# The feed-forward part of a decoder layer in two phases: seven block products for the first matmul, operand forms through DRAM, then the second matmul

## The chip, the cores and the metric

The kernel is one launch on one core of a Trainium2 chip. The metric is device time in microseconds (us), lower is better. Engines are called as in the profile: PE (TensorE matmuls), PEld (its weight loads), DVE (VectorE), ACT (ScalarE), POOL (GpSimd), SP (which issues DMAs).

## The reference

One decoder layer on 512 tokens of width 2048, all float32. The change touches only the last part, the feed-forward part, whose hidden width is 8192:

```python
h = modulate(rms_norm(x, g_pre_mlp[l]), sh2, sc2)
y = jnp.square(jax.nn.relu(h @ w_ff1[l])) @ w_ff2[l]
x = x + gt2[:, None, :] * rms_norm(y, g_post_mlp[l])
```

W1 (`w_ff1`) is 2048 by 8192, W2 (`w_ff2`) 8192 by 2048: 64 MB each, read once. What comes ahead (adaLN, input projection, recurrence, attention, output projection) is the same in both kernels.

## The kernel before

Every matmul works on float32 data in three terms. An operand is split into a high part (rounded to fp32r, the fast float32 form of PE) and a low part (the rest, also fp32r), and a product is summed in PSUM as hi·lo + lo·hi + hi·hi. So each weight tile needs a rounding copy on ACT (`w_hi`) and a subtraction on DVE (`w_lo`), and each tile product is three matmuls with a weight load of 128 columns each.

The feed-forward part goes through the 8192 hidden columns in 16 chunks of 512. For a chunk, `w1_piece` (L928) makes 16 pieces of 12 matmuls (L939 to L941): 128 columns of W1 are the stationary operand, all 512 tokens of h move. ACT takes the sums through relu and square and makes operand forms of them, with DVE (`operand_total`, `operand_low`). The second matmul of the chunk before runs interleaved with it. `product` (L946) makes it by the Strassen-Winograd scheme: a 2-by-2 block product from seven block products instead of eight, of sums of blocks. Two column groups give 14 products of 12 matmuls (L964 to L966), where the token-side form is stationary and 512 columns of a sum of W2 blocks move. `read_product` (L2005) adds each of them from PSUM to the output sum y2 (`yg` in the rows), 16 additions of 128x1024 a chunk. The weight sums are made by `w2_total` on DVE. The table `W_BEFORE` says how many pieces of the next chunk go ahead of each product; `iteration` (L969) is a loop body for chunks 1 to 14. The last chunk's second matmul is direct (`last_unit`, L1028 to L1030), token tile by token tile, so that normalization and stores of three of the four token tiles run beside it; DVE scales (L2138) and SP stores the fourth.

So a full chunk is 192 matmuls for the first product and 168 for the second, all with 512 moving columns. In all the part has 16·192 + 15·168 + 192 + 1 = 5785, the last one adding y2 in the tail. PE's order is written out by hand, and so are those of ACT, DVE, POOL and SP; each waits on semaphores.

## Time and profile before

| what | value |
|---|---|
| median of 3 runs | 2076.15 us (2076.05 to 2076.89) |
| the profiled execution, span | 2076.6 us |
| PE busy in the span | 2045.0 us (98%) |
| DVE busy | 1599.3 us (77%) |
| ACT busy | 811.7 us (39%) |
| first matmul of the feed-forward part, last one's start | 749.89 us, 2068.52 us |
| HBM read, written | 313.20 MB, 10.52 MB |

The profiled span lies within the runs, 0.45 us over their median. Times in rows are microseconds from the span's start unless marked ns. A matmul's recorded duration overlaps with its successor (they are pipelined), so the time that one takes is read from start to start, not from its duration.

### The profile page before, as it was taken

To read this page: it belongs to the slowest core of one execution; us is meant where nothing else is said; L and a number is where in the kernel's file an instruction comes from. 1 tells how busy PE (TensorE), PEld (TensorE's weight loads), DVE (VectorE), ACT (ScalarE), POOL (GpSimd) and SP (SyncE) were. 2 spreads that over 40 slices of the span, in tenths; PEclk is the share of its full clock that TensorE was granted. 3 is DMA by queue.
4 is the path that set the end of the run, shared out by engine and by line. 5 is a ranking of instruction groups with operands and counts; after the bars stand their busy time and mean duration, and the time that the engine had idled before them with its cause. 6 is when DMAs were issued, how large, how long until landed. Compare 5 with 4: busy or idle time off the path is not lost.

```text
span 2076.6 us, 25311 instructions
## 1 busy us (share of the span) xinstructions
PE 2045.0 (98%) x9099; PEld 1670.2 (80%) x9099; DVE 1599.3 (77%) x1843; ACT 811.7 (39%) x1063; POOL 87.7 (4%) x97
## 2 busy tenths in 40 slices
PE   7999999999999999999999999999999999999998
PEld 5787788888778778888888888888888888888886
DVE  7999897776978787687686786776867867867767
ACT  6434622224543364334243343343342433433433
POOL 1001120000220001000000000000000000000000
PEclk9999999999999999999999999999999999999999
DMA  9986568856347843233332332332333323323335
GB/s 368 391 272 194 194 205 290 298 182 201 128 171 266 274 156 112 92 106 103 106 100 91 112 102 91 119 105 97 101 100 112 101 91 111 101 91 113 107 99 197
DMA packets 181600, 324.58 MB, mean 156 GB/s; under 512 B 12601, under 2 KB 49641, under 8 KB 179233
## 3 DMA queue, kind: packets, MB, share of 16 engines
q1 hardware_dynamic: 173600, 302.08, 44.0%
q0 software_dynamic: 3568, 16.95, 2.2%
q10 hardware_dynamic: 4368, 4.73, 0.7%
q8 instruction: 38, 0.62, 0.1%
q14 instruction: 26, 0.20, 0.0%
HBM read 313.20 MB, written 10.52 MB: 156 GB/s over the span
## 4 chain that ended last, share of the span: by engine, by line
PE 90%; DVE 7%; ACT 1%; issue 1%; DMA 0%; DVEq 0%; ACTq 0%
PE pair L939 11%; PE pair L940 11%; PE pair L941 11%; PE pair L964 9%; PE pair L965 9%; PE pair L966 9%; PE bank L568 5%; PE bank L570 5%; PE bank L569 5%; PE bank L580 3%; PE bank L582 3%; PE bank L581 3%; DVE acc L1581 1%; DVE w_lo L1549 1%; DVE stat L1766 1%
## 5 line engine op out<-in xcount | busy, mean ns | idle before, releaser
L2017 DVE TENSOR_TENSOR yg<-yg,pair 128x1024 f32<-128x1024 f32 x240 | 289.6, 1217 | 283.2 <-PE pair L966 283.2
L939 PE MATMUL pair<-h_hi,w_lo 128*128 128x512 f32 x1020 | 397.3, 390 | 0.0
L940 PE MATMUL pair<-h_lo,w_hi 128*128 128x512 f32 x1020 | 396.8, 389 | 0.0
L941 PE MATMUL pair<-h_hi,w_hi 128*128 128x512 f32 x1020 | 396.8, 389 | 0.0
L964 PE MATMUL pair<-w_hi,op_lo 128*128 128x512 f32 x840 | 328.3, 391 | 0.0
L965 PE MATMUL pair<-w_lo,op_hi 128*128 128x512 f32 x840 | 326.9, 389 | 0.0
L966 PE MATMUL pair<-w_hi,op_hi 128*128 128x512 f32 x840 | 326.9, 389 | 0.0
L1072 ACT ACTIVATE w_hi<-raw 128x1024 fp32r<-128x1024 f32 (+1 forms) x114 | 118.3, 1045 | 270.1 <-DMA raw<-in_w_in_dram 155.2
L939 PEld LDWEIGHTS pair<-h_hi,w_lo 128*128 128x128 f32 x1020 | 191.6, 188 | 39.9 <-issue 0.2
L941 PEld LDWEIGHTS pair<-h_hi,w_hi 128*128 128x128 f32 x1020 | 191.5, 188 | 39.9
L940 PEld LDWEIGHTS pair<-h_lo,w_hi 128*128 128x128 f32 x1020 | 191.5, 188 | 39.4
L1356 ACT ACTIVATE w_hi<-w_raw 128x1024 fp32r<-128x1024 f32 x128 | 135.4, 1058 | 210.8 <-PE pair L941 210.8
L568 PE MATMUL bank<-h_hi,w_lo 128*128 128x512 f32 x496 | 198.0, 399 | 0.2
L570 PE MATMUL bank<-h_hi,w_hi 128*128 128x512 f32 x496 | 193.7, 391 | 0.0
L569 PE MATMUL bank<-h_lo,w_hi 128*128 128x512 f32 x496 | 193.7, 390 | 0.0
L964 PEld LDWEIGHTS pair<-w_hi,op_lo 128*128 128x128 f32 x840 | 157.7, 188 | 36.4 <-DVE op_lo L1984 3.7
L966 PEld LDWEIGHTS pair<-w_hi,op_hi 128*128 128x128 f32 x840 | 157.7, 188 | 33.0
L965 PEld LDWEIGHTS pair<-w_lo,op_hi 128*128 128x128 f32 x840 | 157.7, 188 | 32.2
L1581 DVE SCALAR_TENSOR_TENSOR acc<-raw,cc,acc 128x512 f32<-128x512 f32 x210 | 167.4, 797 | 20.2 <-DMA raw<-in_w_ada_dram 15.1
L1394 ACT ACTIVATE w_hi<-raw 128x1024 fp32r<-128x1024 f32 x120 | 126.5, 1054 | 141.0 <-PE pair L966 141.0
L1549 DVE TENSOR_TENSOR w_lo<-raw,w_hi 128x1024 fp32r<-128x1024 f32 (+1 forms) x114 | 144.0, 1264 | 43.4 <-ACT w_hi L1072 42.1
L1959 DVE TENSOR_TENSOR w_lo<-raw,w_hi 128x1024 fp32r<-128x1024 f32 x120 | 146.5, 1221 | 22.8 <-ACT w_hi L1394 22.8
(295 smaller groups left out, 2803.0 us busy)
## 6 DMA issues: line engine op xcount, KB each, us to landing
raw<-in_w_ada_dram SPq DMA_DIRECT2D x128, 512.0 KB, 4.6
w_raw<-in_w_ff_dram SPq DMA_DIRECT2D x128, 512.0 KB, 3.8
raw<-in_w_ff_dram SPq DMA_DIRECT2D x128, 512.0 KB, 4.4
raw<-in_w_in_dram SPq DMA_DIRECT2D x74, 512.0 KB, 4.7
gst<-in_w_ada_dram SPq DMA_DIRECT2D x64, 512.0 KB, 7.8
raw<-in_w_out_dram SPq DMA_DIRECT2D x32, 512.0 KB, 4.8
x_tok<-in_x_dram SPq DMA_DIRECT2D x4, 1024.0 KB, 8.2
xr<-in_x_dram POOLq DMA_DIRECT2D x4, 1024.0 KB, 7.0
```

The lines of the kernel that those rows point to most:

```text
L568: pe.matmul(b[:, :], lo[:, cols], act_hi[:, kt, :], start=(kt == first), stop=False)
L569: pe.matmul(b[:, :], hi[:, cols], act_lo[:, kt, :], start=False, stop=False)
L570: last = pe.matmul(b[:, :], hi[:, cols], act_hi[:, kt, :], start=False, stop=(kt == n_kt - 1))
L939: pe.matmul(b, lo[:, cols], h_hi[:, kt, :], start=(kt == 0), stop=False)
L940: pe.matmul(b, hi[:, cols], h_lo[:, kt, :], start=False, stop=False)
L941: last = pe.matmul(b, hi[:, cols], h_hi[:, kt, :], start=False, stop=(kt == KT - 1))
L964: pe.matmul(bank[:, tt, :], op_lo[:, i, k, tok], hi, start=(fresh and k == 0), stop=False, skip_group_check=True)
L965: pe.matmul(bank[:, tt, :], op_hi[:, i, k, tok], lo, start=False, stop=False, skip_group_check=True)
L966: last = pe.matmul(bank[:, tt, :], op_hi[:, i, k, tok], hi, start=False, stop=(k == 1), skip_group_check=True)
L1549: dve.tensor_tensor(w_lo[:, s, cells], raw[:, slot, cells], w_hi[:, s, cells].bitcast(F32), ALU.subtract).then_inc(lo_ready, 1)
L1581: ins = dve.scalar_tensor_tensor(a, row, cc[:, 2, k:k + 1], a if k else acc_init[:, :], ALU.mult, ALU.add)
L2017: dve.tensor_tensor(y, y, pairs[2 + (i + r) % 2][:, :, :], ALU.subtract if i == 6 else ALU.add).then_inc(product_read, 1)
```

## The change

The first matmul becomes block products as well, and the two matmuls are no longer interleaved.

1. The first 4 blocks of 256 hidden columns (two of the old chunks, 384 matmuls of 512 columns, units `U_MLP` to `U_A`) stay direct. Beside them DVE and ACT make sums of blocks of h, with high and low parts (`t_sums`, `t_low`), kept in SBUF as `T`.
2. Phase A: for the other 28 blocks, seven products each (`first_product`). A product is 8 tiles of 3 matmuls; the stationary operand is a sum of W1 blocks (`total` on DVE), and a form of h for one token half moves: 256 columns, not 512. In all 28·7·24 = 4704 matmuls of 256 columns. W1 comes in 1 MB tiles (`load_tile`), two per block, in three rotating buffers. Results are collected from PSUM by ACT (`copy_sum`, three per block) and DVE (`add_sum`, three per block), then relu, square, sums, high and low forms for a whole block at a time (`rectify`, `square_u`, `operand_sums`, `operand_high`, `operand_low`), and POOL stores the seven forms to a DRAM scratch, high and low apart (`store_forms`: two DMAs of 0.9 MB a block).
3. Phase B: all of the second matmul in 16 groups, each a block of 1024 hidden rows and half of the columns, with 14 half products of 12 matmuls (`half_product`, 512 columns): 2688 matmuls, and one that adds y2 in the tail. The forms come back from DRAM, 1 MB at a time. Two halves of a product add up in PSUM, and so do two of the seven products, so a group has 7 readings to y2 of 128x1024 where the same work had 16 per chunk before.
4. The direct last chunk is gone: the part ends with the last group's product P4, done token half by token half.
5. Both phases are written out without loops.

The diff, cut to its core:

```diff
-    PRODUCTS = 14
-    W_BEFORE = [1, 1, 1, 1, 1, 1, 1, 1, 1, 1, 2, 2, 2, 0]
...
+    CONV = 16
+    BLOCKS = D_FF // 256
+    FIRST = 4
+    U_A = U_MLP + CONV
+    U_B = U_A + 7 * (BLOCKS - FIRST)
+    GROUPS = 16
+    U_END = U_B + 14 * GROUPS
+    G_LAST = U_END - 14
...
+    KINDS = [(P1, P5, P6, P3, P7, P2, P4)] * (GROUPS - 1) + [(P1, P5, P6, P3, P2, P7, P4)]
...
+    CLOSE_AT = {b: {2: 0, 3: 5, 4: 10, 5: 15}.get(b, 7 * (b - 3)) for b in range(2, BLOCKS)}
...
+            def load_tile(kappa):
+                blk, par = divmod(kappa, 2)
+                cols = slice((FIRST + blk) * 256, (FIRST + blk + 1) * 256)
+                sp.dma_start(k_tile[kappa % 3], w_ff12[:, cols].rearrange("(j e p) n -> e p j n", e=2, p=P)[par]
+                             ).then_inc(tile_in[kappa % 3], 16)
...
+            for n in range(U_MLP, U_A):
+                load(main_pos[n])
+            sp.wait_ge(lo_ready, U_MLP + 14)
+            load_tile(0)
+            sp.wait_ge(t_ready, 8)
+            load_tile(1)
+            sp.wait_ge(lo_ready, U_A)
+            load_tile(2)
+            for kappa in range(3, 2 * (BLOCKS - FIRST)):
+                blk, par = divmod(kappa, 2)
+                if par:
+                    sp.wait_ge(w_sum, 4 * blk)
+                    sp.wait_ge(lo_ready, U_A + 7 * (blk - 1) + 1)
+                else:
+                    sp.wait_ge(lo_ready, U_A + 7 * (blk - 1))
+                load_tile(kappa)
...
-            def iteration(ck, first=False):
-                q = 0
-                for n in range(PRODUCTS):
-                    for _ in range(W_BEFORE[n]):
-                        if q == 0 and not first:
-                            pe.wait_ge(relu_done, of((ck, 1), 2, 0))
-                        w1_piece((ck, 1), q, relu_before={0: 1, 2: 2} if first and q == 0 else {})
-                        q += 1
...
+            def first_product(n):
+                blk, pos = a_unit(n)
+                unit_ready(n)
+                if n == U_A + 1:
+                    pe.wait_ge(t_ready, 8)
+                if pos == P1:
+                    pe.wait_ge(relu_done, {0: 1, 1: 3}.get(blk, blk + 3))
+                elif pos == P5 and blk >= 2:
+                    pe.wait_ge(c_added, 3 * (blk - 2) + 1)
+                elif pos == P6:
+                    pe.wait_ge(c_copied, 3 * blk + 1)
...
+                elif pos == P4:
+                    pe.wait_ge(c_added, 3 * blk + 2)
+                out_ = a_bank(blk, pos)
+                fresh = pos in (P1, P5, P2)
+                for j in range(8):
+                    hi, lo = by_tile(w_hi, n)[:, j, :], by_tile(w_lo, n)[:, j, :]
+                    pe.matmul(out_, lo, moving(pos, j, 0), start=(fresh and j == 0), stop=False, skip_group_check=True)
+                    pe.matmul(out_, hi, moving(pos, j, 1), start=False, stop=False, skip_group_check=True)
+                    last = pe.matmul(out_, hi, moving(pos, j, 0), start=False, stop=(j == 7), skip_group_check=True)
+                last.then_inc(unit_used, 1)
+            for n in range(U_A, U_B):
+                first_product(n)
...
+            def half_product(n, tiles, start=True):
+                g, kind, h = b_unit(n)
+                bank, f = pairs_of(g, kind), OPERAND[kind]
+                fresh = kind in (P1, P5, P2) or (g, kind) == (GROUPS - 1, P4)
                 for k in range(2):
...
+                    hi, lo = w_tile(n % RING, k)
+                    for tt in tiles:
+                        tok = slice(tt * P, (tt + 1) * P)
+                        op_hi, op_lo = op[:, f, 0, 2 * h + k, tok], op[:, f, 1, 2 * h + k, tok]
+                        pe.matmul(bank[:, tt, :], op_lo, hi, start=(start and fresh and h == 0 and k == 0), stop=False, skip_group_check=True)
+                        pe.matmul(bank[:, tt, :], op_hi, lo, start=False, stop=False, skip_group_check=True)
+                        last = pe.matmul(bank[:, tt, :], op_hi, hi, start=False, stop=(h == 1 and k == 1), skip_group_check=True)
+                return last
...
+            def rectify(b):
+                blk = b - FIRST
+                act.wait_ge(unit_used, U_A + 7 * blk + 7)
+                stored_through(act, b - 1)
+                step(act.activation(u_forms[:, 3, :], a_bank(blk, P4), ACT.Relu))
+                act.wait_ge(c_added, 3 * blk + 3)
+                act.activation(u_forms[:, 0:3, :], c_sums[:, blk % 2], ACT.Relu).then_inc(relu_done, 1)
...
+            def operand_high(b):
+                act.wait_ge(u_sum, 4 * b + 4)
+                if b >= 2:
+                    if b > 2:
+                        stored_through(act, b - 1)
+                    act.wait_ge(unit_used, U_A)
+                act.activation(stage_of(b), forms_of(b)[:, 1:8, :], ACT.Copy).then_inc(op_hi_ready, 1)
+            def copy_sum(n):
+                blk, pos = a_unit(n)
+                act.wait_ge(unit_used, n + 1)
+                act.activation(c_sums[:, blk % 2, {P1: 1, P5: 2, P6: 0}[pos], :], a_bank(blk, pos), ACT.Copy).then_inc(c_copied, 1)
...
+            for n in range(U_A, U_END):
+                if U_A < n <= U_B and a_unit(n - 1)[1] in (P1, P5, P6):
+                    copy_sum(n - 1)
+                if n + 3 < U_END:
+                    high(n + 3)
+                for b, at in CLOSE_AT.items():
+                    if n - U_A == at:
+                        (rectify_conv if b < FIRST else rectify)(b)
+                        square_u(b)
+                    elif n - U_A == at + 2:
+                        operand_high(b)
...
+            def total(n):
+                if n < U_B:
+                    blk, pos = a_unit(n)
+                    even, odd = k_tile[2 * blk % 3], k_tile[(2 * blk + 1) % 3]
+                    if pos == P5:
+                        dve.wait_ge(tile_in[2 * blk % 3], tile_count(2 * blk))
+                        dve.wait_ge(tile_in[(2 * blk + 1) % 3], tile_count(2 * blk + 1))
+                        if blk == 0:
+                            stored_through(dve, 1)
+                            dve.wait_ge(gate_stored, 16 * 8)
+                        else:
+                            dve.wait_ge(lo_ready, n - 7 + 2 + 1)
+                        args = a_sum[0], even[:, :, P:2 * P], odd[:, :, P:2 * P], ALU.add
...
+            def add_sum(n):
+                blk, pos = a_unit(n)
+                dve.wait_ge(unit_used, n + 1)
+                dve.wait_ge(c_copied, 3 * blk + {P3: 3, P7: 2, P2: 1}[pos])
+                s = c_sums[:, blk % 2, {P3: 0, P7: 2, P2: 1}[pos], :]
+                dve.tensor_tensor(s, s, a_bank(blk, pos), ALU.add).then_inc(c_added, 1)
...
+            operand_low(1)
+            t_sums(2)
+            low(U_MLP + 12)
+            low(U_MLP + 13)
+            t_low(2)
+            t_sums(3)
+            low(U_MLP + 14)
+            t_low(3)
+            total(U_A + 1)
+            low(U_MLP + 15)
+            low(U_A)
+            total(U_A + 2)
+            low(U_A + 1)
+            total(U_A + 3)
...
+            for n in range(U_A, U_END):
+                if n + 2 < U_END:
+                    low(n + 2)
+                if U_A < n <= U_B and a_unit(n - 1)[1] in (P3, P7, P2):
+                    add_sum(n - 1)
+                if n > U_B and (n - U_B) % 2 == 0:
+                    read_product((n - U_B) // 2 - 1)
+                if made_of_sums(n + 4):
+                    total(n + 4)
+                for b, at in CLOSE_AT.items():
+                    if n - U_A == at + 1:
+                        operand_sums(b)
+                    elif n - U_A == at + 3:
+                        operand_low(b)
...
+            sum_squares(0, 7)
+            sum_squares(1, 8)
+            scale_known(0)
+            finish(0)
+            last = y2[:, 2, y_cols(2, 0, 1)]
+            dve.wait_ge(out_tile, 1)
+            dve.wait_ge(y_read, reads_before(7 * GROUPS - 1))
+            dve.tensor_tensor(last, last, pairs[0][:, 0, :], ALU.add).then_inc(y_read, 1)
+            dve.wait_ge(y_read, reads_before(7 * GROUPS - 1) + 1)
+            gate_piece(gated[:, 0, 0, :], last, y_cols(2, 0, 1))
+            gated_at[2, 1] = gate_piece(gated[:, 0, 1, :], y2[:, 2, y_cols(2, 1, 1)], y_cols(2, 1, 1))
+            gate_piece(gated[:, 1, 1, :], y2[:, 3, y_cols(3, 1, 1)], y_cols(3, 1, 1))
+            scale_known(1)
+            finish(1)
+            sum_squares(2, 11)
+            scale_known(2)
+            finish(2)
+            sum_squares(3, 12)
+            dve.wait_ge(out_tile, 2)
+            gated_at[3, 1] = gate_piece(gated[:, 1, 0, :], pairs[0][:, 1, :], y_cols(3, 0, 1))
+            scale_known(3)
+            finish(3)
...
+            def store_forms(b):
+                K, i = divmod(b, 4)
+                pool.wait_ge(op_hi_ready, b + 1)
+                pool.dma_start(u_scr[K, :, :, 0, i, :], stage_of(b).bitcast(F32)).then_inc(u_stored[b % 2], 16)
+                pool.wait_ge(op_lo_ready, b + 1)
+                pool.dma_start(u_scr[K, :, :, 1, i, :], forms_of(b)[:, 1:8, :]).then_inc(u_stored[b % 2], 16)
```

On PE the interleaved stream becomes a stream of narrow matmuls. Before, at the change from `w1_piece` to `product` in the first chunk (`op_lo`, `op_hi`: forms of the chunk before; `pair`: a PSUM bank pair):

```order
L939 MATMUL pair<-h_hi,w_lo 128x512 [waits relu_done]
L940 MATMUL pair<-h_lo,w_hi 128x512
L941 MATMUL pair<-h_hi,w_hi 128x512
L939 MATMUL pair<-h_hi,w_lo 128x512
L940 MATMUL pair<-h_lo,w_hi 128x512
L941 MATMUL pair<-h_hi,w_hi 128x512
L964 MATMUL pair<-w_hi,op_lo 128x512 [waits op_lo_ready,w2_lo]
L965 MATMUL pair<-w_lo,op_hi 128x512
L966 MATMUL pair<-w_hi,op_hi 128x512
```

In the changed kernel, at the change from product P5 to P6 of the first block of phase A (`T`: forms of h; `bank`: half a bank pair):

```order
L1126 MATMUL bank<-T,w_hi 128x256
L1127 MATMUL bank<-T,w_hi 128x256
L1125 MATMUL bank<-T,w_lo 128x256
L1126 MATMUL bank<-T,w_hi 128x256
L1127 MATMUL bank<-T,w_hi 128x256
L1125 MATMUL bank<-T,w_lo 128x256 [waits c_copied,lo_ready]
L1126 MATMUL bank<-T,w_hi 128x256
L1127 MATMUL bank<-T,w_hi 128x256
L1125 MATMUL bank<-T,w_lo 128x256
L1126 MATMUL bank<-T,w_hi 128x256
```

The three-term pattern and the weight load per matmul stay; the moving operand is half as wide, and one wait per product is on `c_copied`, ACT's copy of an earlier result.

On DVE, the end of the direct blocks and the start of phase A (L2101, L2103, L2111: sums of h and their low parts; L1692: low parts of the last direct W1 units; L2186: `total`, weight sums; L2139: `low` of phase A):

```order
L2103 TENSOR_TENSOR ext<-x1T,ext 128x512 [waits t_sum]
L1692 TENSOR_TENSOR w_lo<-raw,w_hi 128x1024 [waits hi_ready]
L2111 TENSOR_TENSOR T<-ext,T 128x2x2x256 [waits h2_hi_ready]
L2111 TENSOR_TENSOR T<-ext,T 128x2x2x256
L2186 TENSOR_TENSOR rows_base<-raw,ext 128x1024 [waits u_stored1,gate_stored,tile_in1,tile_in0]
L1692 TENSOR_TENSOR w_lo<-raw,w_hi 128x1024 [waits hi_ready]
L2139 TENSOR_TENSOR w_lo<-raw,w_hi 128x1024 [waits hi_ready]
L2186 TENSOR_TENSOR rows_base<-rows_base,raw 128x1024 [waits w_sum]
L2139 TENSOR_TENSOR w_lo<-rows_base,w_hi 128x1024 [waits hi_ready]
L2186 TENSOR_TENSOR rows_base<-ext,rows_base 128x1024 [waits lo_ready,w_sum]
L2139 TENSOR_TENSOR w_lo<-rows_base,w_hi 128x1024 [waits hi_ready]
```

The first weight sum, which waits for two W1 tiles (`tile_in0`, `tile_in1`), stands ahead of the low part of the last direct unit, which PE needs before phase A. On SP, the second of these tiles (`load_tile(1)`) is issued after `t_ready` has reached 8, the last of the sums of h.

On DVE at the end, before (L2122, L2157: readings of the last products with their gate; L2138: scaling, two per token tile):

```order
L2138 SCALAR_TENSOR_TENSOR x1r<-yg,stat,x1r 128x2x512 [waits y2_gated,x1r_in,dve_step]
L2138 SCALAR_TENSOR_TENSOR x1r<-gated,stat,x1r 128x2x512 [waits y2_gated]
L2144 TENSOR_REDUCE stat<-stat 128x1 [waits f_ssq]
L2157 TENSOR_TENSOR gated<-pair,G 128x512 [waits out_tile]
L2130 RECIPROCAL stat<-stat 128x1 [waits fin_std]
L2138 SCALAR_TENSOR_TENSOR x1r<-yg,stat,x1r 128x2x512 [waits y2_gated,x1r_in,dve_step]
L2138 SCALAR_TENSOR_TENSOR x1r<-gated,stat,x1r 128x2x512 [waits y2_gated]
```

and in the changed kernel (L2213: readings of a product to y2; L2267: gate; L2323: scaling, all eight of which stand behind that; nine more rows, for token tiles 2 and 3, follow in the same pattern):

```order
L2213 TENSOR_TENSOR y<-y,pair 128x2x512 [waits y_read,unit_used]
L2213 TENSOR_TENSOR y<-y,pair 128x2x512
L2309 TENSOR_REDUCE stat<-stat 128x1 [waits f_ssq] x2
L2314 RECIPROCAL stat<-stat 128x1 [waits row_root]
L2323 SCALAR_TENSOR_TENSOR x1r_a<-y,stat,x1r_a 128x2x512 [waits y2_gated,x1r_in,dve_step]
L2323 SCALAR_TENSOR_TENSOR x1r_a<-y,stat,x1r_a 128x2x512 [waits y2_gated]
L2333 TENSOR_TENSOR y<-y,pair 128x512 [waits y_read,out_tile]
L2267 TENSOR_TENSOR gated<-y,G 128x512 [waits y_read]
L2267 TENSOR_TENSOR gated<-y,G 128x512 x2
L2314 RECIPROCAL stat<-stat 128x1 [waits row_root]
L2323 SCALAR_TENSOR_TENSOR x1r_a<-y,stat,x1r_a 128x2x512 [waits y2_gated,x1r_in,dve_step]
L2323 SCALAR_TENSOR_TENSOR x1r_a<-y,stat,x1r_a 128x2x512 [waits y2_gated]
```

All token tiles are finished behind the last readings to y2, where before three of four were finished ahead of the last product.

## Rows read from the trace of the kernel before

**Rows 1.** The page: busy time, share, instructions; DMA traffic in 40 slices of the span.

```profile
PE 2045.0 (98%) x9099; PEld 1670.2 (80%) x9099; DVE 1599.3 (77%) x1843; ACT 811.7 (39%) x1063; POOL 87.7 (4%) x97
GB/s 368 391 272 194 194 205 290 298 182 201 128 171 266 274 156 112 92 106 103 106 100 91 112 102 91 119 105 97 101 100 112 101 91 111 101 91 113 107 99 197
```

**Rows 2.** Stretches: length; busy (x) PE, PEld, DVE, ACT, POOL; granted clock; DMA share; GB/s.

```profile
752.40:754.00 1.60, 1.60 (x5) 1.15 (x4) 1.60 (x4) 0.60 (x1) 0.00 (x0) 0.50 0.14 32
796.30:2023.00 1226.70, 1226.70 (x5403) 1012.74 (x5402) 899.35 (x852) 455.62 (x498) 3.55 (x3) 1.00 0.32 103
749.90:2068.90 1319.00, 1319.00 (x5810) 1087.59 (x5810) 972.62 (x948) 499.95 (x570) 10.14 (x7) 1.00 0.32 105
```

**Rows 3.** Waits: who waited for what, us in total, times, longest.

```profile
DVE yg L2017 <- PE pair L966: 283.2, 123, 4.7
ACT w_hi L1394 <- PE pair L966: 308.4, 121, 7.1
```

**Rows 4.** Timeline of PE in the steady part: start, us, engine, line, operation.

```profile
1199.68 0.39 PE L939 MATMUL pair<-h_hi,w_lo 128*128 128x512 f32 x1
...
1202.86 0.39 PE L966 MATMUL pair<-w_hi,op_hi 128*128 128x512 f32 x1
```

**Rows 5.** Timeline of PE just after the part's start.

```profile
752.34 1.91 PE L993 MATMUL pair<-h_hi,w_lo 128*128 128x512 f32 x4
754.04 1.05 PE L915 MATMUL bank<-ident,yg 128*128 128x128 f32 x4
```

**Rows 6.** Timeline of narrow matmuls and their loads, in two earlier stages.

```profile
143.50 0.95 PE L599 MATMUL bank<-ones,acc 128*128 128x1 f32 x8
144.28 0.19 PEld L568 LDWEIGHTS bank<-h_hi,w_lo 128*128 128x128 f32 x1
516.95 1.25 PE L816 MATMUL bank<-ident,LP 128*128 128x128 f32 x10
```

**Rows 7.** Groups by line and shape: out<-in xcount, busy, mean ns, idle before.

```profile
L939 PEld LDWEIGHTS pair<-h_hi,w_lo 128*128 128x128 f32 x1020 | 191.6, 188 | 39.9 <-issue 0.2 <-ACT u_raw L1404 0.2
L744 PE MATMUL bank<-kT,qT 128*128 128x384 f32 x16 | 6.5, 487 | 0.0
L744 PE MATMUL bank<-kT,qT 128*128 128x256 f32 x16 | 4.7, 377 | 0.0
```

**Rows 8.** Groups of DVE and ACT, by line and shape.

```profile
L2017 DVE TENSOR_TENSOR yg<-yg,pair 128x1024 f32<-128x1024 f32 x240 | 289.6, 1217 | 283.2 <-PE pair L966 283.2
L1984 DVE TENSOR_TENSOR op_lo<-u_raw,op_hi 128x512 fp32r<-128x512 f32 x60 | 41.0, 683 | 0.6 <-ACT op_hi L1420 0.6
L1763 DVE SCALAR_TENSOR_TENSOR LP<-nF,bank 128x256 f32<-128x256 f32 x8 | 3.8, 471 | 0.0
L1356 ACT ACTIVATE w_hi<-w_raw 128x1024 fp32r<-128x1024 f32 x128 | 135.4, 1058 | 210.8 <-PE pair L941 210.8
```

**Rows 9.** DMA issues: xcount, KB each, median us from issue to landing.

```profile
raw<-in_w_ff_dram SPq DMA_DIRECT2D x128, 512.0 KB, 4.4
x_scratch<-yg POOLq DMA_DIRECT2D x4, 1024.0 KB, 4.4
out_dram<-x1r SPq DMA_DIRECT2D x8, 512.0 KB, 3.1
```

**Rows 10.** Timeline of the end.

```profile
2068.52 0.39 PE L1030 MATMUL pair<-w_hi,op_hi 128*128 128x512 f32 x1
2068.95 0.60 ACT L1528 ACTIVATE junk<-pair 128x512 f32<-128x512 f32 x1 [1.62 <-PE pair L1030]
2070.65 1.28 DVE L2138 SCALAR_TENSOR_TENSOR x1r<-yg,stat,x1r 128x1024 f32<-128x1024 f32 x1
2071.86 1.28 DVE L2138 SCALAR_TENSOR_TENSOR x1r<-gated,stat,x1r 128x1024 f32<-128x1024 f32 x1
```

More of the change, by code:

```diff
@@ L1033, in _ @@
[L1033 to L1053 removed]
+            for q in range(KT):
+                w1_piece(1, q)
@@ L1056, in _ @@
+            last.then_inc(out_tile, 1)
+            pe.wait_ge(y_read, reads_before(7 * GROUPS - 1))
+            pe.matmul(pairs[0][:, 1, :], ident[:, :], y2[:, NT - 1, y_cols(NT - 1, 0, 1)], start=True, stop=False, skip_group_check=True)
+            for h in range(2):
+                last = half_product(U_END - 2 + h, range(1, 2), start=False)
+            last.then_inc(out_tile, 1)
         @block.scalar
@@ new lines, in _ @@
+                if kt in (9, 10, 11, 12):
+                    shift_full(kt - 9)
+            for kt in range(4, 8):
+                shift_full(kt)
+            high(U_MLP + 8)
+            t_high(0)
+            for kt in range(8, 12):
+                shift_full(kt)
+            high(U_MLP + 9)
+            for kt in range(12, 16):
+                shift_full(kt)
+            rectify_conv(0)
+            square_u(0)
+            high(U_MLP + 10)
+            t_high(1)
+            rectify_conv(1)
```

986 lines of the change are left out of this document (479 added, 507 removed).

## The prediction

> **What bounds the kernel now.** Read the page first: PE is busy in 98% of the span, DVE in 77% [rows 1]. Next the stretches: from the first to the last matmul of the feed-forward part PE has no idle time at all, at granted clock 1.00, the higher level (2.4 GHz), after a short start, while DVE, ACT and the DMA engines have room [rows 2]. The waits agree: DVE and ACT wait for PE, 283.2 and 308.4 us at these two lines [rows 3], not PE for them. So the part costs the number of matmuls times what one takes from start to start. In the timeline 14 matmuls take 1202.86 - 1199.68 = 3.18 us [rows 4], 227 ns each; the long stretch gives the same, 1226.70 us for 5403 [rows 2]. I use 0.227 us. At 2.4 GHz 512 columns alone are 213.3 ns, so 13.3 ns come on top.
>
> The change therefore stands or falls with one number that the old trace doesn't have: x, the time from start to start of a matmul with 256 moving columns that has a weight load of its own.
>
> **The price of a narrow matmul.** From below: the ten transposes L816, each with its own load, take 1.25 us [rows 6]; less some 0.27 us that the last one runs on, nine steps take 0.98 us, 109 ns each. They are plain float32, whose columns take (487 - 377)/128 = 0.86 ns [rows 7], so 128 of them stream about as long as 256 fp32r columns do at 2.4 GHz (106.7 ns). Eight matmuls of one column show the weight load alone: from the first, at 143.50, to the load of the ninth matmul, at 144.28, seven steps take 0.78 us, 111 ns [rows 6]. The 188 ns of a load's recorded duration [rows 7] overlap with its neighbours and are no price.
>
> From above: if the 13.3 ns are a fixed cost of each fp32r matmul, x = 106.7 + 13.3 = 120 ns. If they are a rate (a column takes 227/512 = 0.443 ns), x is 113.5 ns. For a rate speaks the start of the part: at granted clock 0.50 (1.2 GHz) [rows 2] four fp32r matmuls of 512 columns take 754.04 - 752.34 = 1.70 us [rows 5], 425 ns each; 512/1.2 is 427. Nothing comes on top there, with the same loads, so the excess appears only when columns are wanted at 2.4 per ns. I take **x = 0.114 us**, the rate and half a nanosecond for a load that needs 111 ns of it, and keep 0.109 and 0.120 as ends.
>
> The Trainium skill, page "TensorE: Matmul & The Clock Gate", section "Back-to-back issue gap", gives N/2.4 + 2.5 ns, which is 109 ns for 256 columns, but also 216 ns for 512, where the rows show 227. By that rule the sum below would end at 1985.7 us.
>
> **The sum.**
> - Removed: 5785 - 384 direct ones that stay - 2689 of phase B = 2712 matmuls of 512 columns. 2712 x 0.227 = -615.6 us.
> - Added: 28 blocks x 7 products x 8 tiles x 3 terms = 4704 matmuls of 256 columns. 4704 x 0.114 = +536.3 us. In columns this is 1/8 less than the direct product of those 28 blocks, which is all that a block scheme gives; the two take 2688 x 0.227 = 610.2 us before. The other 24 of the 2712 come from the last chunk's direct form.
> - DVE in phase A: a block takes PE 168 x 0.114 = 19.2 us. DVE has 11 subtractions or sums of 128x1024 at 1.22, three additions of 128x256 from PSUM at 0.47 [rows 8], four sums of 128x256 at some 0.4 and one of 128x1792 at some 2.0 (both estimates along the line through 0.683 for 512 and 1.217 for 1024 columns): 18.4 us by recorded durations. Back to back they overlap by some 0.07 us (1.21 from start to start where the duration is 1.28 [rows 10]), which makes about 17.1 for the 19. So it fits at 89 to 96%. Cost 0, but this is the thinnest cover of the change: without it the block takes DVE's time.
> - DVE in phase B: 14 low parts, 8 sums and 7 readings of 128x1024, 29 x 1.22 = 35.4 us against 168 x 0.227 = 38.1. Cost 0. ACT has half that work at 1.06 each [rows 8] and waits today. Cost 0.
> - DMA: a block of phase A moves 2 MB of W1 and 1.8 MB of stores in 19.2 us, some 200 GB/s; a group of phase B 4 MB of W2 and some 3.5 MB of forms in 38.1 us, the same. Today it is 103 [rows 2], and 368 and 391 in the first slices [rows 1]. A W1 tile of 512 KB lands 4.4 us after its issue, a store of 1 MB on POOL as well [rows 9]; the tightest new wait, the high forms that may be overwritten only after the store of the low ones, leaves 3.3 products of 24 x 0.114, some 9 us, the odd W1 tile nearly four, some 10. SP and POOL have no other work here. Cost 0.
> - From the direct blocks to phase A: on DVE the first weight sum, which waits for a tile issued only after the last sum of h, stands ahead of the last direct unit's low part. The tile's landing (4.4 us for half its size [rows 9]), the sum, and the low part, 1.22 each [rows 8], against some 5.4 us of PE work left (two units of 12 at 0.227): a stall of 1.3 to 5 us. I take +3. From A to B a first load of forms waits for the last store; the early blocks are long stored, so +1 (0 to 3).
> - The end: today the last matmul starts at 2068.52, DVE scales the last tile from 2070.65 to 2073.14 [rows 10], and the store ends the span at 2076.6. In the changed kernel DVE has, from the start of the last product on, two readings (2.4 us), an addition and four gates of 512 columns (5 x 0.68), eight scalings at 1.21 to 1.28 (9.8) and some 2.8 us of small steps with their waits, 18.4 us, then the last store, 3.5; PE needs 6.2 of these (25 x 0.227 and the run-on of the last). So 15.7 us lie behind PE's end in place of 7.7: +8 (4 to 10).
>
> Together 2076.6 - 615.6 + 536.3 + 3 + 1 + 8 = 2009.3 us against the profiled span; the median is 0.45 lower, so I predict **2009 us**, 3.2% less. The change pays as long as x is below (615.6 - 12)/4704 = 128 ns.
>
> **Rivals.**
> - Fixed excess: x = 120 ns, +564.5 instead of +536.3, so 2037 us. For it: 227 ns are just 544 cycles at 2.4 GHz, 512 and a round 32, at every matmul. Against: no excess at 1.2 GHz [rows 2, 5], and the transposes pay only 2 ns over their columns [rows 6].
> - Narrow matmuls as fast as transposes: x = 109 ns, 1986 us. For it: those have a load each as well. Against: their columns come at half the rate, and the fp32r rows pay at the full rate [rows 4]. DVE's 17.1 to 18.4 us a block against 18.3 would then begin to bound.
> - DVE, the stores or the W1 tiles bound phase A: a block takes 1 to 2 us more than PE's, x 28 = 28 to 56 us, 2037 to 2065. For it: DVE at some 90% or more, twice the DMA traffic, and chains of short steps (relu, square, sums, forms, store) that wait for each other across ACT, DVE and POOL. Against: DVE and ACT wait for PE today [rows 3], and the landings have double their time.
> - Slower: load and stream share a reading rate. The most that the old trace shows is 512 columns and 128 weight columns in 227 ns, 2.82 per ns [rows 4]. If that is a limit, a narrow matmul, 256 + 128, takes 136 ns: 4704 x 0.136 = +639.7, with the 12 us 2112.7 us. It decides from x = 128 ns on, that is below 3.0 per ns. Nothing in the rows goes faster, so nothing excludes it; the transposes at 256 in 109 ns (2.35) are within it. Against: at 1.2 GHz the excess is gone though the load is still there, and a rate limit on the stream alone explains that more simply. The same page of the Trainium skill, section "Step-by-step: what each phase is for", gives load and stream a reading port each, which speaks against it; no row here shows that.
> - That the change doesn't do what it says is excluded: the order has 4704 rows of 256 columns and no loop.
>
> **How the numbers follow.** Forecast (x of 0.112 to 0.118 and stalls up to 10 us, 2000 to 2035): 0.60. Fixed excess: 0.14. As fast as transposes: 0.07. DVE or DMA bound: 0.12, of which 0.02 without a gain. Slower: 0.07. A measurement tells 0.2%, some 4 us, from no change. Faster is then 0.60 + 0.14 + 0.07 + 0.10 = 0.91, the same 0.02, slower 0.07. The range 1990 to 2050 holds the forecast, the fixed excess and half of the bound phase A, 0.80; it leaves out 1986 below and all from 2050 above.
>
> **What would show it.** Start to start of lines L1125 to L1127 in the changed trace: 113 to 115 ns is right, 120 the second case, 109 the third, 136 the slower one. Blocks of phase A 19.2 us apart with DVE waiting for PE: right; PE waiting for `lo_ready` or `c_added`: DVE binds. A gap on PE of about 3 us before the first narrow matmul, and 15.7 us from the last matmul to the end, would bear out the small terms. I am wrong if the sum of gaps on PE in phase A is over 20 us, or x is outside 0.109 to 0.120.

## The result, and the profile after

The changed kernel takes 2056.57 us (median of 4 runs, 2056.17 to 2057.89) against 2076.1 us of the kernel before (2075.55 to 2076.89): ratio 0.9905, 95% interval 0.9891 to 0.9919, about 20 us faster. I had predicted 2009 us and a range of 1990 to 2050. The sign was right; the gain is 29% of what I forecast, and the time lies above the range.

The page of the profiled execution (span 2056.1 us, the slowest of the four runs), busy time and the DMA traffic in 40 slices, to be read against [rows 1]:

```profile
PE 1999.9 (97%) x11091; PEld 1730.9 (84%) x11091; DVE 1738.8 (85%) x2010; ACT 950.6 (46%) x1208; POOL 142.0 (7%) x160
GB/s 368 392 280 192 203 196 292 298 181 205 122 166 274 269 167 161 123 200 191 203 207 178 211 183 203 196 198 281 313 221 246 173 195 245 188 182 244 203 165 102
```

The same stretches as in [rows 2], now by phase: direct blocks, phase A, phase B, and the time behind PE's last matmul (length; busy (x) of PE, PEld, DVE, ACT, POOL; granted clock; DMA share; GB/s):

```profile
749.90:849.20 99.30, 92.58 (x404) 75.42 (x404) 73.49 (x90) 54.10 (x68) 4.40 (x5) 0.95 0.42 133
849.20:1423.50 574.30, 566.98 (x4705) 566.42 (x4705) 487.84 (x535) 335.91 (x396) 54.43 (x58) 0.99 0.60 197
1423.50:2040.30 616.80, 611.66 (x2686) 504.69 (x2686) 542.20 (x478) 246.77 (x247) 4.56 (x7) 1.00 0.59 210
2041.95:2056.10 14.15, 0.00 (x0) 0.00 (x0) 10.18 (x15) 1.68 (x6) 0.00 (x0) 0.57 0.71 276
```

PE has idle time where it had none: 6.7 us in the first stretch, 7.3 in phase A, 5.1 in phase B. The rest of the miss is inside PE's busy time. The timeline of phase A, against [rows 4]:

```profile
1000.20 0.28 PE L1125 MATMUL bank<-hsE,w_lo 128*128 128x256 f32 x1
...
1002.96 0.28 PE L1127 MATMUL bank<-hsE,w_hi 128*128 128x256 f32 x1
```

From the first to the last of these are 23 steps, 2.76 us: a narrow matmul takes **0.120 us**, not 0.114. That was my second case (13.3 ns on top of 256 columns), which alone gave 2037 us; the waits add the other 20.

The largest wait of the direct blocks, in the timeline of SP, PE, DVE and ACT:

```profile
833.78 0.37 SPq L514 DMA_DIRECT2D ext<-in_w_ff_dram  x1
...
835.86 0.39 PE L1049 MATMUL pair<-hsO,w_hi 128*128 128x512 f32 x1
839.36 1.22 DVE L2186 TENSOR_TENSOR rows_base<-raw,ext 128x1024 f32<-128x1024 f32 x1 [5.60 <-issue]
840.50 1.22 DVE L1692 TENSOR_TENSOR w_lo<-raw,w_hi 128x1024 fp32r<-128x1024 f32 x1
...
841.77 0.79 PE L1047 MATMUL pair<-hsE,w_lo 128*128 128x512 f32 x1 [5.53 <-DVE w_lo L1692]
```

SP issues the second W1 tile at 833.78. DVE stands 5.6 us in front of the first weight sum until the tile is there, and only then makes the low part that PE's last direct unit needs: PE idles from 835.86 on, 5.7 us. This is the step I had put at 1.3 to 5 us.

The largest wait of phase A, in the timelines of POOL, PE, ACT and DVE:

```profile
877.28 0.93 POOL L2486 DMA_DIRECT2D u_scratch<-u_forms  x1 [2.70 <-DVE u_forms L2128]
...
886.56 0.28 PE L1127 MATMUL bank<-hsO,w_hi 128*128 128x256 f32 x1
887.32 0.38 ACT L1538 ACTIVATE u_forms<-bank 128x256 f32<-128x256 f32 x1 [7.74 <-DMA u_scratch<-u_forms]
...
889.57 1.04 ACT L1584 ACTIVATE w_hi<-ext 128x1024 fp32r<-128x1024 f32 x1
889.70 0.43 DVE L2117 TENSOR_TENSOR u_forms<-u_forms 128x256 f32<-128x256 f32 x1 [3.67 <-ACT u_forms L1546]
...
891.17 1.22 DVE L2139 TENSOR_TENSOR w_lo<-ext,w_hi 128x1024 fp32r<-128x1024 f32 x1
892.31 0.41 DVE L2194 TENSOR_TENSOR c_sums<-c_sums,bank 128x256 f32<-128x256 f32 x1
...
892.87 0.55 PE L1125 MATMUL bank<-T,w_lo 128*128 128x256 f32 x1 [6.03 <-DVE c_sums L2194]
```

To close a block is to make its forms out of its finished products: relu, square, sums, high part, low part. ACT's relu of block 4 waits 7.7 us until the low forms of block 3, issued at 877.28, are stored, since there is one buffer of forms. Queued behind the relu on ACT is the high part of a weight tile (889.57); on DVE the sums of the forms wait for relu and square (889.70), and behind them stand that tile's low part and an addition (891.17, 892.31). PE's product P4 needs both. Behind this gap PE runs slowly for a while; the stretch:

```profile
893.50:896.50 3.00, 3.00 (x16) 3.00 (x16) 3.00 (x5) 1.06 (x1) 0.88 (x1) 0.50 0.52 214
```

Granted clock 0.50, the lower level (1.2 GHz): 17 matmuls of 213 ns, 1.6 us more. Behind the 5.7 us gap eight wide ones pay the same 1.6 us.

At the start of phase B the DMA engines are full, with waits of PE of 0.5 and 2.2 us inside this stretch (at 1431 and 1435) and one of 2.1 us just behind it (at 1467):

```profile
1410.00:1467.00 57.00, 54.59 (x293) 46.72 (x292) 42.12 (x40) 24.18 (x24) 5.91 (x8) 1.00 1.01 400
```

In the timeline of DVE two W2 tiles come late there:

```profile
1429.85 1.22 DVE L2186 TENSOR_TENSOR raw<-raw 128x1024 f32<-128x1024 f32 x1 [6.28 <-DMA raw<-in_w_ff_dram]
...
1467.21 1.23 DVE L2186 TENSOR_TENSOR raw<-w_tiles 128x1024 f32<-128x1024 f32 x1 [6.42 <-DMA w_tiles<-in_w_ff_dram]
```

### The profile page after: what moved, and what is told of

Its sections match the earlier page's. It is cut to its first block, busy times and chain, and to the rows that moved or that the text cites. A ratio compares the mean times of both kernels' runs of the same rounds, so it can differ in the third digit from the quotient of the medians.

```text
span 2056.1 us, 28074 instructions
## 1 busy us (share of the span) xinstructions
PE 1999.9 (97%) x11091; PEld 1730.9 (84%) x11091; DVE 1738.8 (85%) x2010; ACT 950.6 (46%) x1208; POOL 142.0 (7%) x160
## 4 chain that ended last, share of the span: by engine, by line
PE 51%; DVE 4%; DMA 3%; issue 1%; ACT 1%; DVEq 0%; SPq 0%; ACTq 0%
PE pair L1143 9%; PE pair L1145 9%; PE pair L1144 9%; PE bank L1125 8%; PE bank L1127 8%; PE bank L1126 8%; DMA u_scratch<-u_forms 1%; DVE w_lo L2139 1%; DMA w_tiles<-in_w_ff_dram 1%; DMA raw<-in_w_ff_dram 1%; DVE u_forms L2128 0%; DVE y L2213 0%; DVE rows_base L2186 0%; DVE raw L2186 0%; DVE y L2267 0%
## 5 line engine op out<-in xcount | busy, mean ns | idle before, releaser
L1143 PE MATMUL pair<-w_hi,op 128*128 128x512 f32 x896 | 350.0, 391 | 4.3 <-DVE w_lo L2139 2.3
L1144 PE MATMUL pair<-w_lo,op 128*128 128x512 f32 x896 | 349.3, 390 | 0.0
L1145 PE MATMUL pair<-w_hi,op 128*128 128x512 f32 x896 | 349.2, 390 | 0.0
L1125 PE MATMUL bank<-T,w_lo 128*128 128x256 f32 x896 | 254.7, 284 | 6.4 <-DVE c_sums L2194 6.0
L1126 PE MATMUL bank<-T,w_hi 128*128 128x256 f32 x896 | 254.4, 284 | 0.0
L1127 PE MATMUL bank<-T,w_hi 128*128 128x256 f32 x896 | 254.3, 284 | 0.0
L2139 DVE TENSOR_TENSOR w_lo<-raw,w_hi 128x1024 fp32r<-128x1024 f32 x183 | 223.0, 1220 | 27.7 <-ACT w_hi L1584 27.7
L1724 DVE SCALAR_TENSOR_TENSOR rows_base<-raw,cc,rows_base 128x512 f32<-128x512 f32 x224 | 178.2, 796 | 29.7 <-DMA raw<-in_w_ada_dram 19.6
L1143 PEld LDWEIGHTS pair<-w_hi,op 128*128 128x128 f32 x896 | 168.6, 188 | 40.9 <-DVE w_lo L2139 3.1
L1145 PEld LDWEIGHTS pair<-w_hi,op 128*128 128x128 f32 x896 | 168.7, 188 | 35.1
L1144 PEld LDWEIGHTS pair<-w_lo,op 128*128 128x128 f32 x896 | 168.6, 188 | 35.1 <-issue 0.2
L1692 DVE TENSOR_TENSOR w_lo<-raw,w_hi 128x1024 fp32r<-128x1024 f32 (+1 forms) x129 | 162.1, 1258 | 42.6 <-ACT w_hi L1199 41.1
L1125 PEld LDWEIGHTS bank<-T,w_lo 128*128 128x128 f32 x896 | 172.9, 193 | 6.8 <-DVE w_lo L2139 6.2
L1126 PEld LDWEIGHTS bank<-T,w_hi 128*128 128x128 f32 x896 | 173.0, 193 | 0.0
L1127 PEld LDWEIGHTS bank<-T,w_hi 128*128 128x128 f32 x896 | 172.9, 193 | 0.0
L2213 DVE TENSOR_TENSOR y<-y,pair 128x1024 f32<-128x1024 f32 x104 | 126.5, 1217 | 14.2 <-PE pair L1145 14.2
```

The source lines that it names most:

```text
L1125: pe.matmul(out_, lo, moving(pos, j, 0), start=(fresh and j == 0), stop=False, skip_group_check=True)
L1126: pe.matmul(out_, hi, moving(pos, j, 1), start=False, stop=False, skip_group_check=True)
L1127: last = pe.matmul(out_, hi, moving(pos, j, 0), start=False, stop=(j == 7), skip_group_check=True)
L1143: pe.matmul(bank[:, tt, :], op_lo, hi, start=(start and fresh and h == 0 and k == 0), stop=False, skip_group_check=True)
L1144: pe.matmul(bank[:, tt, :], op_hi, lo, start=False, stop=False, skip_group_check=True)
L1145: last = pe.matmul(bank[:, tt, :], op_hi, hi, start=False, stop=(h == 1 and k == 1), skip_group_check=True)
```

## The experiments

Each run changes the changed kernel, or an earlier experiment where that is said; times are medians, of four runs where a range stands. The kernel before took 2076.5 to 2077.3 us beside them, against 2076.1 beside the changed kernel, so a difference of about 1 us between runs of different sessions means little.

**1. What a matmul of a given width costs.** Groups of 24 extra matmuls behind the last one:

```diff
+            probe(b0, S_[:, 0:128], M_[:, 0:512])
+            probe(b0[:, 0:384], S_[:, 0:128], M_[:, 0:384])
+            probe(b1[:, 0:256], S_[:, 0:128], M_[:, 0:256])
+            probe(b0[:, 0:256], S_[:, 0:128], M_[:, 0:256], acc=False)
+            probe(b1[0:64, 0:512], S_[:, 0:64], M_[:, 0:512])
...
```

> The changed kernel with groups of 24 extra matmuls behind its last one, results unused: fp32r with 512, 384 and 256 moving columns into an accumulating bank; 256 columns that each start afresh; 512 and 256 columns with only 64 stationary columns, 256 with 32; plain float32 with 512 and 256; bf16 with 256 and 128. Theory (a fixed excess of 13.3 ns for every fp32r matmul): start to start 227, 173, 120 ns at 512, 384, 256 columns, 120 for those that start afresh, and again 227 and 120 with 64 or 32 stationary columns. Rival 1 (the weight load takes time from the stream): 227, 173 and 120 too with 128 stationary columns, but with 64 the excess halves (220 at 512, 113 at 256) and with 32 it falls to a quarter (110 at 256). Rival 2 (adding into PSUM costs it): those that start afresh take 109 at most. Rival 3 (a rate, as I had predicted, and something else in phase A adds 6 ns): 113.5 at 256, 170 at 384. All expect plain float32 at 429 and 215.

The groups by shape (stationary rows*columns, then out; busy, mean ns). A recorded duration is some 163 ns longer than the step to the next matmul (389 against 227, 283 against 120 above), which is to be taken off:

```profile
L1184 PE MATMUL pair<-w_lo,w_hi 128*128 128x384 f32 x24 | 4.3, 335 | 0.0
L1184 PE MATMUL pair<-w_lo,w_hi 128*64 128x256 f32 x24 | 2.9, 276 | 0.0
L1184 PE MATMUL pair<-w_lo,w_hi 128*32 128x256 f32 x24 | 2.9, 276 | 0.0
L1184 PE MATMUL pair<-ident,ones 128*128 128x256 bf16 x24 | 2.8, 272 | 0.0
L1184 PE MATMUL pair<-ident,ones 128*128 128x128 bf16 x24 | 1.5, 219 | 0.0
```

In order: 172, 113, 113, 109 and 56 ns. Plain float32 leaves two records per matmul, 429 ns each at 512 columns and 216 at 256, as all expected. With 128 stationary columns 384 columns take what the fixed excess says (173; the rate says 170). The 256 columns that add into the bank and those that start afresh have a stretch each:

```profile
2049.30:2052.10 2.80, 2.80 (x25) 2.80 (x24) 1.04 (x1) 0.00 (x0) 0.00 (x0) 1.00 0.81 315
2052.10:2055.00 2.90, 2.90 (x26) 2.90 (x25) 0.00 (x0) 0.00 (x0) 0.00 (x0) 1.00 0.34 130
```

The counts include those cut at the edges; from the first of the 48 to the matmul behind them are 5.74 us, 119.7 ns each, and the two stretches don't differ: rival 2 falls. But with 64 stationary columns the price of 256 falls to 113, as the first rival says, and with 32 it stays there, which that rival doesn't say; and 512 columns with 64 stationary ones take 230, which neither says. So neither holds whole.

**2. More widths.** The same with other shapes.

> As in the first run on widths, groups of 24 extra fp32r matmuls behind the last one, results unused: 512 moving columns with 128, 96, 64, 32 stationary ones; 384 with 64 and 32; 256 with 128, 96, 64, 16; 192 and 128 with 128. Open is why 256 columns took 120 ns with 128 stationary columns but 113.5 with 64 and with 32, while 512 with 64 took 230. Theory (the weight load takes time from the stream, a part that grows with its columns, and 113.5 is what 256 columns take without it): 256 with 96 lies between, 117; 256 with 16 is 113.5; 384 with 64 or 32 is 170; 512 with 32 is 227, so that its excess is a rate. Rival (a fixed excess of a matmul that goes with the stationary width in steps): 256 with 96 is 120 or 113.5, 384 with 64 and with 32 is 166.7, 512 with 32 is 220. Both expect 120 and 227 with 128, and 111 or more at 128 moving columns, where the weight load bounds.

```profile
L1184 PE MATMUL pair<-w_lo,w_hi 128*32 128x512 f32 x24 | 5.7, 394 | 0.0
L1184 PE MATMUL pair<-w_lo,w_hi 128*64 128x384 f32 x24 | 4.3, 335 | 0.0
L1184 PE MATMUL pair<-w_lo,w_hi 128*128 128x256 f32 x24 | 3.0, 282 | 0.0
L1184 PE MATMUL pair<-w_lo,w_hi 128*96 128x256 f32 x24 | 2.9, 278 | 0.0
L1184 PE MATMUL pair<-w_lo,w_hi 128*16 128x256 f32 x24 | 2.9, 276 | 0.0
L1184 PE MATMUL pair<-w_lo,w_hi 128*128 128x192 f32 x24 | 2.8, 273 | 0.0
L1184 PE MATMUL pair<-w_lo,w_hi 128*128 128x128 f32 x24 | 2.8, 274 | 0.0
```

From start to start 256 moving columns take 120, 116 and 113 ns with 128, 96 and 16 stationary ones: the price goes down with the weight load to 113, which my rate gives too, and no further. At 192 and 128 moving columns 128 stationary ones cost 110 to 112, what the load alone took in [rows 6]. So where stream (113) and load (111) need nearly the same, the matmul takes 120. That their closeness is the reason is likely and not shown: at 384 and 512 columns a narrower load brings nothing (173 and 230 to 232), against both theories, and with 128 stationary columns the prices at 512, 384 and 256 are all 13.3 ns above the columns' own time at 2.4 GHz. Shown is the price at each width; what in the engine makes it stays open.

**3. The order on DVE before phase A.**

```diff
             t_low(3)
-            total(U_A + 1)
             low(U_MLP + 15)
             low(U_A)
+            total(U_A + 1)
             total(U_A + 2)
```

> On DVE, at the end of the direct blocks, the first weight sum of phase A moves behind the low parts of the last direct unit and of phase A's first unit; nothing else. Theory (PE's 5.9 us before the last direct unit are the wait of DVE's queue for the second W1 tile): this gap goes, one of about 1.5 us comes before the second unit of phase A, since its sum still needs the tile; with the nine matmuls that ran at granted clock 0.50 behind the gap the time falls by 4 to 7 us, to 2050 to 2053. Rival (the tile is what bounds, the order is nothing): the gap moves whole behind the first unit of phase A and the time stays within 1.5 us of 2056.6.

2050.53 us (2048.99 to 2051.73), 6 us less. The 5.7 us gap is gone, one of 0.95 us stands before the second unit of phase A, and no stretch at the lower clock follows. As the theory said; the tile's lateness costs 1 us, the order the rest.

**4. Closing later.** Two entries of the table that says at which unit of phase A ACT closes a block (a unit is one product, 24 matmuls):

```diff
-    CLOSE_AT = {b: {2: 0, 3: 5, 4: 10, 5: 15}.get(b, 7 * (b - 3)) for b in range(2, BLOCKS)}
+    CLOSE_AT = {b: {2: 0, 3: 5, 4: 12, 5: 17}.get(b, 7 * (b - 3)) for b in range(2, BLOCKS)}
```

> ACT closes the first two blocks of phase A (relu, squares, forms) two units later: at units 12 and 17 in place of 10 and 15; nothing else. Theory (the 6.2 us gap of PE at 886.6 is ACT's relu waiting for the store of block 3's forms with the copy of a product from PSUM queued behind it, for which DVE's addition and then PE's product P4 wait; those of 1.0 and 0.6 us at 906 and 925 are the same): the copies go ahead, the gap at 886.6 falls to under 1.5 us, with it the stretch at granted clock 0.50 behind it, the time falls by 5 to 9 us, to 2048 to 2052. Rival (the W1 tile that came 3.3 us late for DVE at 884.8 bounds): the gap stays at 4 us or more and the time within 2 us of 2056.6.

2059.43 us, slower by 3. The gap at 886.6 fell to 0.6 us as expected, but gaps of 5.6 and 3.6 us came at 906 and 923, at the next two closings, for the same store:

```profile
906.64 0.38 ACT L1538 ACTIVATE u_forms<-bank 128x256 f32<-128x256 f32 x1 [7.14 <-DMA u_scratch<-u_forms]
...
923.50 0.38 ACT L1538 ACTIVATE u_forms<-bank 128x256 f32<-128x256 f32 x1 [5.22 <-DMA u_scratch<-u_forms]
```

So the store was named rightly, but what it holds up isn't a copy, as I had written (the copies were done by 878.6), and the remedy was wrong. From the relu of block 3 (867.5 in the changed kernel) to the issue of its low store are 10 us, and the store, beside a W1 tile's load, takes 10 more (877.28 to the relu at 887.32): a chain of 20 us, while closings stand 5 units, 14.4 us, apart.

**5. Closings spread**, on the changed kernel:

```diff
-    CLOSE_AT = {b: {2: 0, 3: 5, 4: 10, 5: 15}.get(b, 7 * (b - 3)) for b in range(2, BLOCKS)}
+    CLOSE_AT = {b: {2: 0, 3: 6, 4: 12, 5: 19, 6: 25}.get(b, 7 * (b - 3) + 4) for b in range(2, BLOCKS)}
```

> ACT closes a block of phase A every 6 to 7 units (at 0, 6, 12, 19, 25, then 7 units apart, four units after the block's last product), where the changed kernel closes the first ones every 5 units; nothing else. Theory (since there is one buffer for a block's forms, a closing waits for the store of the block before, a chain of relu, square, sums, high, low and store of 17 to 20 us; closings 14.4 us apart must stall, wherever they stand, which is why closing later only moved the gap): the gaps of PE at 886.6, 906 and 925 all go, with the stretch at granted clock 0.50, and the time falls by 7 to 10 us, to 2046.5 to 2049.5. Rival (the DMA engines lack the room for stores and W1 tiles in these 60 us, whatever the order): gaps of 5 us or more in sum stay, the time is 2053 or more.

2044.49 us (2044.01 to 2045.6), 12 us less, more than expected: all three gaps of phase A are gone with their slow stretch, and the one at 1467 as well. Why that last one goes isn't shown.

**6. Loads that aren't urgent.** POOL's loads of gate and residual wait for three groups of phase B:

```diff
-            pool.wait_ge(unit_used, U_B)
+            pool.wait_ge(unit_used, U_B + 42)
```

> POOL's loads of the second gate and of the residual (5 MB in all, needed only at the end) wait until three groups of phase B are done; nothing else. Theory (from about 1410 to 1467 us the DMA engines are full at some 400 GB/s, and a W2 tile for the second group that is queued beside these loads lands late; the 2.3 us gap of PE at 1467 and ten matmuls at granted clock 0.50 behind it are the price): both go, 3 to 5 us, to 2052 to 2054; the gaps at 1431 and 1435 stay. Rival (the forms and W2 tiles alone fill the DMA engines): the gap at 1467 stays over 1.5 us, the time within 1.5 us of 2056.6.

2055.27 us, 1.3 less. The gap at 1467 is gone, those at 1431 and 1435 stay, as expected, but the gain is under half of it: a stretch at the lower clock still comes, now behind the 2.2 us gap at 1435. By time alone 1.3 us would show little; what shows the theory is the gap that is gone.

**7. The three edits together** (3, 5 and 6).

> The three edits together: low parts of the last direct unit first, closings spread, late loads of the gate and the residual. Theory (each removes its own gap): the gains add up, 6 + 8 + 1.5, to 2040 to 2043; PE's gaps in the feed-forward part, 22 us in the changed kernel, fall to 8 at most, and what is left of the difference to the 2009 I predicted is the 28 us of 4704 matmuls at 120 in place of 114 ns and the gaps at the start of phase B. Rival (the gaps hide each other: DMA traffic that is spread in one place collides in the next): 2046 or more.

2037.44 us (2037.01 to 2039.93), 19 less than the changed kernel: 6.0 + 12.1 + 1.3 = 19.4 add up. That is in part chance, since experiments 5 and 6 both remove the gap at 1467. PE's gaps fall from some 22 to some 7 us in sum, of which 2.7 at 1428.6 is the largest, and no matmul runs at the lower clock any more.

**8. The W2 tile ahead of a form's load**, on top of these.

```diff
             load_operand(0, P1)
-            load_operand(0, P5)
             sp.wait_ge(w_sum, 4 * (BLOCKS - FIRST))
             load_w2(0, 2)
+            load_operand(0, P5)
```

> As the run with the three edits, and SP issues the first group's third W2 tile ahead of the second form's load at the start of phase B. Theory (PE's gaps of 0.5 and 2.2 us at 1431 and 1435 are DVE's wait for that tile, which is queued behind two loads of forms in full DMA engines): the gap of 2.2 us goes and no new one over 1 us comes; 2 to 4 us less than the run without, with the stretch at granted clock 0.50 behind it. Rival (DMA traffic bounds the start of phase B, whatever its order): the form comes late instead, a gap of 2 us or more stands before its product, and the time is within 1.5 us.

2038.06 us, no gain, and a gap of 3.1 us stays: the theory falls for this kernel. In the changed kernel the tile did come late (it landed at 1429.8, and DVE waited 6.3 us for it); with the closings spread it is in time, and in the run of experiment 7 the timeline of ACT shows the relu again, of the last block, with the next high parts of W2 behind it:

```profile
1425.20 0.38 ACT L1538 ACTIVATE u_forms<-bank 128x256 f32<-128x256 f32 x1 [6.36 <-DMA u_scratch<-u_forms]
```

**9. The last closing later**, on experiment 7:

```diff
-    CLOSE_AT = {b: {2: 0, 3: 6, 4: 12, 5: 19, 6: 25}.get(b, 7 * (b - 3) + 4) for b in range(2, BLOCKS)}
+    CLOSE_AT = {b: {2: 0, 3: 6, 4: 12, 5: 19, 6: 25, BLOCKS - 1: 204}.get(b, 7 * (b - 3) + 4) for b in range(2, BLOCKS)}
```

> The run with the three edits, and ACT closes the last block of phase A (its relu, which waits for the store of the block before) four units of phase B later; nothing else. Theory (the 2.7 us gap of PE at 1428.6 is this relu, with the high parts of the next W2 tiles queued behind it on ACT, and not the W2 tile): the gap falls under 1 us, the time by 2 to 4 us, to 2033.5 to 2035.5. Rival (full DMA engines bound the start of phase B: a tile or a form comes late in any order): 2 us of gaps or more stay within the first two groups, the time is 2036 or more.

2032.61 us (2032.41 to 2034.61), ratio to the kernel before 0.9788 (0.9772 to 0.9805): faster than both kernels, and 4.8 us below experiment 7, more than expected; 1.1 us of that is an earlier start of the feed-forward part in the profiled execution (748.13 against 749.19), which the edit doesn't touch. The gap is down to 0.2 us, and phase A and B have no other over 0.7 us until the last product. Phase A and phase B by the windows, which may be held against those above:

```profile
839.70:1404.80 565.10, 564.56 (x4704) 564.36 (x4703) 485.98 (x536) 338.70 (x398) 52.56 (x56) 1.00 0.62 199
1404.80:2016.70 611.90, 611.07 (x2693) 504.87 (x2691) 548.82 (x484) 248.38 (x249) 6.41 (x9) 1.00 0.59 214
```

4704 x 0.120 = 564.5 us: phase A is now PE's time and nothing else.

**10. Both** (8 and 9).

> The same with the W2 tile's load ahead of the form's as well. Theory (the relu was the wait, the order of the loads is nothing): within 1.5 us of the run with the last closing moved alone. Rival (both stood in the way, the tile just behind the relu): 1.5 us or more below that run.

2035.33 us (2033.36 to 2036.0), 2.7 more than experiment 9 by the medians, outside the 1.5 us of the theory, with ranges that overlap. The start of phase B has no gap in either. In its profiled execution 11 wide matmuls ran at the lower clock at 749 us, ahead of all the edits, 2.2 us; the tile's order brings no gain, so the rival falls, and nothing more can be read from the pair.

**11. How much cover DVE has.** On experiment 9, phase A without the term of the low part of h:

```diff
-                    pe.matmul(out_, hi, moving(pos, j, 1), start=False, stop=False, skip_group_check=True)
```

> The run with the last closing moved, with the term of the low part of h left out of phase A's matmuls (3136 narrow ones in place of 4704): this asks how thick the cover over DVE and the stores is. PE alone would need 112 x 0.120 = 13.4 us a block in place of 20.2. Theory (DVE's 17.1 to 18.4 us a block, as I had costed it, and the chain of closing and store of 17 to 20 us come next): blocks come 17 to 19 us apart, the time falls by 33 to 88 us, PE waits for lo_ready or for relu_done. Rival (DVE and the stores have much more room than I thought): blocks come 13.4 to 15 us apart, 145 to 188 us less. Other rival (the chain through the one buffer of forms bounds already): 19.5 us apart or more, under 20 us less.

1998.8 us in one run, 34 less. Blocks come 17.0 to 20.0 us apart, 18.4 in the mean of those behind the first three, where PE alone would need 13.4. The stretch from 900 to 1200 us, with DVE busy 93% of the time:

```profile
900.00:1200.00 300.00, 247.38 (x1830) 237.68 (x1830) 277.56 (x312) 190.46 (x227) 30.08 (x33) 0.94 0.63 211
```

And the waits (engine and line, waited for what: us, times, longest), where PE's weight loads wait for DVE's low parts:

```profile
PEld bank L1125 <- DVE w_lo L2138: 112.6, 84, 6.1
```

The theory holds, at the low end of its gain. PE also ran part of this stretch at the lower clock (0.94 in the mean), behind its waits. In the full kernel a block takes PE 20.2 us against some 18.4 here: that is the cover.

## Why the prediction was wrong, point by point

**The step that failed first is the price x.** "I take x = 0.114 us, the rate and half a nanosecond for a load that needs 111 ns of it". The 113 ns are there for 256 columns, as long as the weight load is 64 columns or fewer (experiments 1 and 2). The half nanosecond for the load was wrong: I took a load of 111 ns as hidden beneath a stream of 113, and with the full load of 128 columns the matmul takes 120. What in the engine makes these 6 ns stays open. 4704 x 6 ns = 28.2 us. Nor is the excess a plain rate: 384 columns take 173 ns, where the rate gives 170. That the excess is gone at 1.2 GHz [rows 5], my argument for the rate, is right and does not settle this: it speaks as well for a load that has room beside a stream of half the speed. The number was in the rivals, at 0.14, for a reason (a round 32 cycles at each matmul) that fits 512, 384 and 256 columns with 128 stationary ones and fails for narrower loads. By the rule of the Trainium skill's page "TensorE: Matmul & The Clock Gate", section "Back-to-back issue gap", which leaves the weight load out, 256 columns take 109 ns; so they do here in bf16, with a load each (109), and not in fp32r.

**The second is "Cost 0" for stores and for the closing of a block.** My rows gave a store of 1 MB 4.4 us [rows 9]; the median of the low stores in the changed kernel is 6.8, and the one that stalls block 4, beside the loads of two W1 tiles, took 10. I compared this with the room of one wait, 9 us, and not the whole chain, 20 us, with the 14.4 us between the first closings. Cost in phase A: gaps of 8.0 us and 1.6 at the lower clock, 9.6 in sum; removed by experiment 5. I had this as a rival, "the stores or the W1 tiles bound phase A", but at 1 to 2 us for each of 28 blocks; it is a cost of the first closings only, since from then on 7 units, 20.2 us, lie between them.

**From the direct blocks to phase A** the mechanism was right and the size short: 3 us in the sum; 7.4 in gaps, with 1.6 at the lower clock, 9.0 (experiment 3). I had not counted the slow stretch that follows a gap, nor that the tile (5.6 us for 1 MB) starts only when the sums of h are done, which was late itself: ACT's rounding of a pair of them, at 822.19, had waited 8.0 us for a store of forms, which took 11.

**From A to B**: 1 us in the sum, 4.8 in gaps and 1.4 at the lower clock, 6.2. I had costed DMA by the mean of a group (some 200 GB/s, and phase B shows 210), where the start asks for 400: the forms of the first two groups in one piece, W2, the last stores and early loads of gate and residual. Experiments 5 and 6 each remove the gap at 1467; of the one at 1435 the late W2 tile was one cause by the trace (no run tests it alone), and with the closings spread the last block's relu in ACT's queue is left, which experiment 9 moves.

**The end**: 15.7 us behind PE's last matmul in the sum, 14.15 measured. PE waited another 1.7 us inside its last product.

Together: 28.2 + (9.0 - 3) + 9.6 + (6.2 - 1) - 1.6 + 1.7 = 49.1 us over the predicted 2009.3, less 1.25 us by which the feed-forward part starts earlier (748.64 for 749.89): 47.9, where 46.8 were measured; the 1.1 us between them stay open.

Neither of the two signs of being wrong that I had named last came: x is 0.120, the end that I had kept, and the gaps in phase A are 8 us, not over 20. The range failed in another way. I priced the rivals one at a time, and "fixed excess" alone gave 2037; that price and waits of 20 us came together, for which 2050 left no room.

Right were the counts of matmuls, the price of the wide ones, DVE's time per block (predicted 17.1 to 18.4 us; 397.04 us busy from 940 to 1400, 17.4 a block) and the mean DMA traffic of phase A (197 for some 200). With the waits taken out (experiment 9) the same sum with x = 0.120 and 6.5 us for the end gives 2032.0 us against a profiled 2030.8.

## What to carry to other kernels

- A matmul whose moving operand streams about as long as its weight load takes can cost more than either: here 120 ns against 113 and 111. Halving the moving width does not halve the price (227 to 120); measure the price with a group of spare matmuls of that very shape before a block scheme is costed.
- With one buffer between a producer and a store, set the whole chain, with the store at its time beside other traffic, against the time between two uses, at the start of a phase apart from the steady state. Moving one use later only moves the gap; spreading all of them removes it.
- Look for what stands behind a waiting instruction in an in-order queue: three of the gaps here were the parts of a weight tile, ready to be made, behind a wait that PE didn't need. The gaps of 5.7 and 6.2 us here each cost some 1.6 us more in matmuls at the lower clock.
